# Placing a page step's other TensorE work ahead of its twelve projection matmuls

## What was changed

The page scores, page values, prompt values and prompt scores move below the other pieces, and the first of the two runs of fill moves to the end: a step is now the page's transposes, the selection and softmax pieces with `prompt_turn`, then scores and values, then four k-steps (twelve matmuls) in one run. Nothing is added or taken away, and no other engine's program changes.

```diff
                 if t < PAGES:
                     turn_page(t)
-                run(fill, 2)
-                if t % 4 == 0 and 4 <= t <= PAGES:
-                    page_scores(t // 4 - 1)
-                if t % 4 == 0 and LAG <= t < LAG + PAGES:
-                    for v in range(t - LAG, t - LAG + 4):
-                        page_values(v)
+
                 if t % 16 == 1 and t > 16 and t < 144:
                     gate_sums(t // 16 - 1, t)
...
                 if t % 4 == 0 and 20 <= t < 84:
                     prompt_turn(t // 4 - 5)
-                if t % 4 == 1 and 21 <= t < 85:
-                    prompt_values(t // 4 - 5)
-                if t % 4 == 2 and 18 <= t < 82:
-                    prompt_scores(t // 4 - 4)
                 if t == 87:
                     turn_mixing()
...
                 if t in (90, 92, 94, 96, 98):
                     turn_gated((t - 90) // 2)
+
+                if t % 4 == 0 and 4 <= t <= PAGES:
+                    page_scores(t // 4 - 1)
+                if t % 4 == 0 and LAG <= t < LAG + PAGES:
+                    for v in range(t - LAG, t - LAG + 4):
+                        page_values(v)
+                if t % 4 == 1 and 21 <= t < 85:
+                    prompt_values(t // 4 - 5)
+                if t % 4 == 2 and 18 <= t < 82:
+                    prompt_scores(t // 4 - 4)
                 if t in (100, 102, 104, 106, 108):
                     spatial((t - 100) // 2)
-                run(fill, 2)
+                run(fill, 4)
```

## The computation

```python
def mixer_inputs(x, norm_g, w_in, ln_g, ln_b):
    h = rmsnorm(x, norm_g)
    proj = jnp.einsum('bsd,de->bse', h, w_in)          # 1024 -> 5632 columns
    q, k, v, g_a, u, v_s, g_b, m_a, m_b = jnp.split(proj, SPLIT_POINTS, axis=-1)
...
def moba_prompt(q, k, v, rel_table):                   # 512 rows: every past key takes part
...
        p = jax.nn.softmax(jnp.concatenate([s_sel, s_own], axis=-1), axis=-1)
        out = jnp.einsum(...p, v_sel) + jnp.einsum(...p, v_own)
...
def moba_sample(q, k, v, cache_k, cache_v, layer, page_table, rel_table):
    k_full = cache_k[layer, page_table[:, :n_full * ppb]]         # 8 samples x 16 pages
    gate = jnp.einsum('bthd,bnhd->bhtn', q, mean of k over blocks)
    _, sel = lax.top_k(gate, n_sel)
    p = jax.nn.softmax(jnp.concatenate([s_sel, s_loc], axis=-1), axis=-1)
...
def merge_branches(x, attn, sgu, g_a, g_b, m_a, m_b, w_pa, w_pb, w_o):
    mixed = sigmoid(m_a) * ((attn * silu(g_a)) @ w_pa) + sigmoid(m_b) * ((sgu * silu(g_b)) @ w_pb)
    return x + mixed @ w_o
```

## Baseline

| | before |
|---|---|
| median of three runs | 636.0 us (634.18 to 636.12) |
| the profiled execution's own time | 634.33 us |
| its span | 632.4 us |
| TensorE matmuls, busy share of the span | 92% |
| VectorE, busy share | 50% |
| ScalarE, busy share | 35% |
| granted TensorE clock, mean | 0.984 |
| DMA, mean rate | 181 GB/s |

### Its profile

How to read it: one execution, slowest core, us unless ns; L and a number is a source line. 1 busy time by engine, 2 the same in 40 slices (tenths; PEclk the granted TensorE clock), 3 DMA queues, 4 the chain that set the end, 5 groups by cost and what they waited for, 6 DMA issues and landing times.

```text
span 632.4 us, 15240 instructions
## 1 busy us (share of the span) xinstructions
PE 579.9 (92%) x6242; PEld 543.1 (86%) x6242; DVE 318.8 (50%) x701; ACT 219.3 (35%) x470; POOL 28.3 (4%) x40
## 2 busy tenths in 40 slices
PE   3899998999999999999999989999999897769991
PEld 2799998998899899899889889989999897669990
DVE  5532223446447446566756746944623637651306
ACT  5422322324334433554444512412522313333213
POOL 1310111000000000000000000100000000000002
PEclk9999999999999999999999999999999999789996
DMA  8346233655685676765666678758775577242003
GB/s 293 110 125 239 91 120 97 192 183 168 171 273 158 217 240 190 222 220 172 210 204 217 212 229 286 247 155 265 240 219 168 197 259 250 67 133 68 1 1 141
DMA packets 76102, 114.60 MB, mean 181 GB/s; under 512 B 5481, under 2 KB 40306, under 8 KB 76034
## 3 DMA queue, kind: packets, MB, share of 16 engines
q1 hardware_dynamic: 74802, 110.27, 55.0%
q0 software_dynamic: 1232, 3.36, 1.8%
HBM read 109.07 MB, written 4.53 MB: 180 GB/s over the span
## 4 chain that ended last, share of the span: by engine, by line
PE 76%; DVE 13%; ACT 5%; issue 2%; DMA 1%; SPq 0%; POOL 0%; DVEq 0%; ACTq 0%; POOLq 0%
PE BK L424 46%; PE BK L544 8%; PE BK L444 4%; PE BK L556 4%; PE BK L568 4%; DVE WL L961 2%; PE BK L618 2%; ACT WH L763 1%; PE BK L635 1%; PE BK L625 1%; DVE G L1242 1%; DVE XR L982 1%; ACT SC L861 1%; DMA SGC<-in_gating_constants 1%; ACT FJ L943 1%
## 5 line engine op out<-in xcount | busy, mean ns | idle before, releaser
L424 PE MATMUL BK<-XH,WH 128*128 128x272 f32 x704 | 223.7, 318 | 1.4 <-DVE XL L991 1.4
L424 PE MATMUL BK<-XH,WL 128*128 128x272 f32 x704 | 203.9, 290 | 0.0
L424 PE MATMUL BK<-XL,WH 128*128 128x272 f32 x704 | 203.0, 288 | 0.0
L424 PEld LDWEIGHTS BK<-XH,WH 128*128 128x128 f32 x704 | 133.2, 189 | 12.2 <-issue 9.2
L424 PEld LDWEIGHTS BK<-XL,WH 128*128 128x128 f32 x704 | 133.8, 190 | 0.5 <-issue 0.5
L424 PEld LDWEIGHTS BK<-XH,WL 128*128 128x128 f32 x704 | 133.1, 189 | 0.0
L961 DVE TENSOR_TENSOR WL<-WRAW,WH 128x1024 fp32r<-128x1024 f32 x62 | 75.9, 1224 | 109.1 <-ACT WH L763 108.9
L544 PE MATMUL BK<-CST,KRAW 128*128 128x128 f32 x512 | 77.1, 273 | 2.4 <-DVE ATS L1135 2.2
L763 ACT ACTIVATE WH<-WRAW 128x1024 fp32r<-128x1024 f32 x64 | 67.4, 1053 | 18.8 <-PE BK L444 18.8
L1055 DVE COPY KT<-BK 128x512 f32<-128x512 f32 x64 | 44.2, 690 | 57.0 <-PE BK L544 56.9
L544 PEld LDWEIGHTS BK<-CST,KRAW 128*128 128x128 f32 x512 | 60.2, 140 | 4.5 <-issue 4.1
(11 more groups left out here) (183 smaller groups left out, 766.0 us busy)
## 6 DMA issues: line engine op xcount, KB each, us to landing
KRAW<-in_cache_k SPq DMA_DIRECT2D x128, 256.0 KB, 3.3
VRAW<-in_cache_v SPq DMA_DIRECT2D x128, 256.0 KB, 3.6
WRAW<-in_w_in SPq DMA_DIRECT2D x22, 1024.0 KB, 5.5
WRAW<-in_w_pa SPq DMA_DIRECT2D x8, 512.0 KB, 5.9
WRAW<-in_w_o SPq DMA_DIRECT2D x4, 1024.0 KB, 5.1
XR<-in_x_prompt SPq DMA_DIRECT2D x4, 512.0 KB, 6.4
WRAW<-in_w_pb SPq DMA_DIRECT2D x4, 512.0 KB, 5.6
FX<-in_x_prompt SPq DMA_DIRECT2D x4, 512.0 KB, 6.9
```

What stands on the lines that cost most here:

```text
L424: last = mm(BK[h][:, 0:HALF], w[:, n % 2, k, :], x[:, k, cols], start=(k == 0 and w is WH and x is XA), stop=(k == KC - 1 and w is WL))
```

## Forecast, written ahead of the run

TensorE, strictly in order and with 76% of the chain, was taken to set the pace in the page steps. The time before, plus 6 us of wait, less a gain of 1 to 2 us, gave 640.5 us, range 634 to 644.5.

## Measured

Slower: a run takes 1.9% more time than it did.

The changed kernel takes 647.24 us in the median of four runs (645.94 to 648.91) against 635.09 us (634.13 to 636.12) of the kernel before, now with a fourth run: a ratio of 1.0193, with a 95% interval of 1.0156 to 1.023. Forecast were 640.5 us, 634 to 644.5. The profiled execution took 645.94 us, its span is 644.0 us against 632.4 us before.

A forecast was written before the change was run, and what follows sets the result against it.

The forecast's parts named there:

- 6 us of new wait: TensorE at prompt_turn waits for VectorE's scaled probabilities: about 1.1 us per fourth block, 0.4 per third, 6 us in all.
- The direction: Whole kernel: slower than before, chance 0.63, against 0.21 for within 0.3% and 0.16 for faster.
- the sum of five distances: TensorE, scores' start to prompt_turn: 1.07 + 1.58 + 0.36 + 1.58 + 0.36 = 5.0 us; its input ends after 6.1.
- Most distances stay: TensorE's page steps: pieces that both stood after six matmuls now both stand before twelve; only prompt_turn's distance shrinks.
- A gain of 1 to 2 us: TensorE's page steps: inserted work no longer cuts the matmul run, and small waits grow shorter; 1 to 2 us gained.
- The faster outcome: A 0.08 us break between matmuls and other work falls away in roughly 90 steps: 7 us, 630 us; faster: chance 0.16.
- small waits: Small waits in TensorE's page steps grow shorter; counted within the gain of 1 to 2 us, without a size of their own.

The follow-up runs named there:

- the second profile of the changed kernel: The changed kernel run once more, unaltered, side by side with the kernel before: 647.22 us against 634.42 us, ratio 1.0197.

## Looking back

### Why the prediction was wrong

The prediction was 640.5 us, at most 644.5: 4.5 us more than the 636.0 us of the three runs of before that were known, made of 6 us of new wait and 1 to 2 us of gain. Measured are 647.24 us, 12.15 more than the 635.09 us of before in four runs. The direction held and its main cause too; the gain did not come, and other pieces lost time that the sum put at nothing.

**The main cause.** TensorE's matmuls start in the order of the program, and none starts during a wait. The change placed `prompt_turn` (the transposes of the prompt's attention probabilities) directly behind the page's transposes, ahead of 1.9 us of page scores and values that used to cover the softmax on VectorE and ScalarE. For blocks of 512 keys the softmax needs 6.1 us from the start of the scores, and TensorE now comes by after 5.0. The first weight load of `prompt_turn` then waits 1.14 us. With this one piece put back behind the page scores and values, and all else left as changed, the kernel took 639.06 us, 1.0034 of before (1.0011 to 1.0057), where the changed kernel is at 1.0193. With this one piece alone moved in the kernel before, it took 641.34 us (1.0083). With the softmax's scaling left out of the changed kernel, the page steps grew by 2.83 us instead of 8.93.

**The wait and its size.** The prediction counted 1.1 us for each fourth block and 0.4 for each third, 6 us in all, from the sum of five distances in the timeline of before. The page steps of the changed kernel with the scaling and without it differ by 1.12 and 0.50, 6.5 us in all. This step held, in its cause and nearly in its size.

**"Most distances stay": this step failed.** The prediction held that two pieces which both move from behind six matmuls to ahead of twelve keep their distance, and so their waits. That is true of the two pieces on TensorE. It is not true of what stands between them on VectorE, whose list was not moved. The first `gate_sums` shows it. In the kernel before, where the transposes of page 16 start at 146.37, the block sums that it needs run like this:

```profile
147.94 1.23 DVE L961 TENSOR_TENSOR WL<-WRAW,WH 128x1024 fp32r<-128x1024 f32 x1 [0.51 <-ACT WH L763]
...
149.08 0.68 DVE L1087 TENSOR_REDUCE KP<-BK 128x4 f32<-128x512 f32 x1
...
150.96 0.17 DVE L1094 TENSOR_TENSOR R<-CST,KP 128x16 f32<-128x16 f32 x1
...
151.28 0.37 PE L588 MATMUL BK<-R,CST 128*128 128x24 f32 x2 [0.40 <-DVE R L1094]
```

and in the changed kernel, where that page starts at 148.30, like this:

```profile
149.88 1.23 DVE L962 TENSOR_TENSOR WL<-WRAW,WH 128x1024 fp32r<-128x1024 f32 x1 [0.51 <-ACT WH L764]
...
151.02 0.68 DVE L1088 TENSOR_REDUCE KP<-BK 128x4 f32<-128x512 f32 x1
...
152.90 0.17 DVE L1095 TENSOR_TENSOR R<-CST,KP 128x16 f32<-128x16 f32 x1
...
153.21 0.37 PE L588 MATMUL BK<-R,CST 128*128 128x24 f32 x2 [1.15 <-DVE R L1095]
```

The page scores come earlier, but VectorE first has to split the next weight tile (L961 and L962), 1.57 us behind the page's start in one and 1.58 in the other, and so the sums are ready 4.8 us behind that start in both. `gate_sums` comes by 0.75 us earlier and waits so much longer. The Trainium skill, PSUM — Partial Sum Buffer, section "Engine vs sequencer instructions", says that VectorE and ScalarE work their queues strictly first in, first out; the rows agree, with the reduction starting only as the split ends. The `prompt_scores` in the step behind a `gate_sums` shows it too. It waits for the gated output of the block ahead (G). On VectorE's list that output stands behind the selection of a sample's blocks, which starts with copying the gate's sums (GS). Before, VectorE copies them 0.38 us behind the start of `gate_sums`:

```profile
200.61 0.30 PE L588 MATMUL BK<-R,CST 128*128 128x24 f32 x2
...
200.99 0.17 DVE L1099 COPY GS<-BK 128x24 f32<-128x24 f32 x1
...
203.78 0.28 DVE L1173 TENSOR_TENSOR G<-BK,G 128x128 f32<-128x128 f32 x1
```

In the changed kernel `gate_sums` follows the page's transposes at once, and VectorE has to copy those (KT) first, so the 0.38 us become 0.81. The gated output too starts 0.43 us later behind `gate_sums` than before, and `prompt_scores` waits for it:

```profile
204.29 0.30 PE L588 MATMUL BK<-R,CST 128*128 128x24 f32 x2
...
204.49 0.69 DVE L1056 COPY KT<-BK 128x512 f32<-128x512 f32 x1 [0.56 <-PE BK L544]
...
205.10 0.17 DVE L1100 COPY GS<-BK 128x24 f32<-128x24 f32 x1
...
207.89 0.28 DVE L1174 TENSOR_TENSOR G<-BK,G 128x128 f32<-128x128 f32 x1
...
208.23 0.49 PE L618 MATMUL BK<-KTS,QT 64*128 64x128 f32 x4 [0.47 <-DVE G L1174]
```

The waits of `gate_sums` and `prompt_scores` that grew are in the kernel with `prompt_turn` put back as well (2.2 and 1.8 us against 0.7 and 0.9 before), so they belong to the other moves. Gross they are 2.7 us in the changed kernel. Of that, 0.75 is the last wait of `gate_sums`, which lies behind the start of the last page (1.01 us against 0.26). Of the rest some is given back in neighbouring steps, and the page steps without `prompt_turn` grew by 1.2 us net.

**"A gain of 1 to 2 us": this step failed.** Nothing was gained by the longer run. Where nothing waits, the steps with the scores of a second, third and fourth block take 2.77, 2.99 and 3.21 us in both kernels. The prediction had said why, and then did not hold itself to it: a change of tile shape is paid behind the transposes as it was behind the matmuls. By the starts in the traces, the first matmul of the scores follows 0.22 us behind a projection matmul and 0.20 us behind a transpose, where two projection matmuls follow each other at 0.125 us and two transposes at 0.11. The faster outcome that the prediction named, 0.08 us saved in 90 steps, is thereby excluded. Nor did small waits shrink: that of the page's transposes for the sample outputs (L544) is 2.2 us in both. The steps with prompt values are 0.44 us shorter in all, but they are 0.46 us shorter too where `prompt_turn` alone was moved, without any run of twelve. On the contrary, the steps with `prompt_turn` take 0.06 to 0.14 us longer each apart from the wait, 1.2 us in all. That is not the price of this one piece by itself: in the steps of first and second blocks, which never wait, it is 0.77 us in all in the changed kernel, 0.18 with `prompt_turn` alone moved, and 0.12 with it alone put back. The starts show a part of it. What follows the page values after the change back to full tiles are now projection matmuls, whose first two starts take 0.20 and 0.23 us, where it was `prompt_turn` with 0.20 and 0.16. In the steps of first blocks the turning of a sample's local probabilities, which stood directly behind the page values, now stands directly behind the page's transposes, and its 0.20 us of entry come on top of the change from `prompt_turn` to the scores and of the change back.

**What was not in the sum.** 0.8 us lie between the last page and the output projection. Up to 50 us behind the last page's start every profile with the new order, also the one with `prompt_turn` put back, is 0.64 us late, which the last wait of `gate_sums` accounts for; beyond that point the stretch differs by -0.6 to 0.2 us from profile to profile, with the old order too. 1.84 us of the first profile lie ahead of the first page, where the programs are the same; the second profile of the changed kernel spent 0.2 us less there than the one of before. Whether the new order makes a slow opening more frequent stays open.

In sum, of 8.93 us in the page steps 6.5 are the wait for the softmax, 1.2 the new neighbours in the steps with `prompt_turn`, and 1.2 the remaining steps with their smaller waits; 4.5 had been forecast. With the 0.64 us behind the last page that is 9.6 us. The medians differ by 12.15 us in the first comparison and by 12.8 in a second one, so 2.6 to 3.3 us of the measured loss have no cause shown here.

### What to carry to other kernels

Before pieces of one in-order engine are regrouped, write down for each what it waits for and which of its neighbours covered that wait; here a piece lost 1.9 us of cover, came by after 5.0 us for a chain of 6.1, and waited 1.1 us at each fourth block. A distance that is kept on one engine says nothing where the producer's engine has a list of its own: look for what stands ahead of the producer there, and what paces that. And a longer run of equal matmuls is worth what the trace shows at its edges: here the edges were moved and not removed, and the run gained nothing.

### What the runs showed of the hardware

TensorE changes between the projection's matmuls and the page's transposes without a break: the next matmul starts 0.03 us behind the last transpose and the one after it 0.21, together about the ordinary 0.11 + 0.125. A change to weights of 64 rows, or of 64 or 32 columns, puts some 0.09 us on top, whether it comes from a matmul or from a transpose. The change back is spread over two starts: 0.20 and 0.16 us to transposes, 0.20 and 0.23 to projection matmuls, which is 0.15 and 0.18 us more than two ordinary starts.

The opening of the kernel differs between executions, with the same instructions up to the first page, by the level of TensorE's clock. Its projection matmuls start 0.23 us apart at the lower level (1.2 GHz) and 0.125 at the higher (2.4 GHz). In the kernel before and in the second profile of the changed kernel they are at 0.125 from about 25 us on. In the first profile of the changed kernel they had reached 0.125 at 18 us already, stood at 0.23 from 21 us and came to 0.125 for good at 29 us. The windows from 20 to 30 us (matmuls busy with their count, weight loads, VectorE, ScalarE and GpSimd likewise, then the granted clock, the DMA share and GB/s) show it in the counts, 62 matmuls before

```profile
20.00:30.00 10.00, 9.71 (x62) 9.16 (x63) 5.62 (x11) 2.36 (x6) 2.87 (x2) 1.00 0.33 107
```

and 47 in that profile:

```profile
20.00:30.00 10.00, 9.93 (x47) 9.24 (x48) 5.40 (x9) 2.15 (x5) 2.83 (x2) 0.53 0.31 105
```

The column of the granted clock has 1.00 for the kernel before, although its matmuls up to 24 us stand 0.23 us apart; there the spacing says more than the column. The fall came behind a wait of 1.5 us for VectorE, but the other profiles have such a wait at the same place. The two other long openings have the lower level elsewhere: with `prompt_turn` put back the matmuls stand 0.23 us apart from 101.6 to 105 us, and in the changed kernel without the normalisation up to 28.7 us and again from 104 to 107 us. What decides, no run here shows.
